# V rows gathered by 8 tokens x 16 slots, combined by 32-column matmuls in column groups

### Which function is being tuned?

```python
def peer(h, P, l):
    '''PEER: PEER_HEADS product-key retrieval heads over PEER_EXPERTS single-neuron experts.'''
    b, t, d = h.shape
    m = b * t
    x = h.reshape(m, d)
    q = (x @ P['p_w_q'][l]).reshape(m, PEER_HEADS, 2, PEER_DKEY)
    s = jnp.einsum('mhpd,hpnd->mhpn', q, P['p_sub_keys'][l]).astype(F32)
    top_s, top_i = lax.top_k(s, PEER_TOPK)
    n_cand = PEER_TOPK * PEER_TOPK
    cand_s = (top_s[:, :, 0, :, None] + top_s[:, :, 1, None, :]).reshape(m, PEER_HEADS, n_cand)
    cand_e = (top_i[:, :, 0, :, None] * PEER_NKEYS + top_i[:, :, 1, None, :]).reshape(m, PEER_HEADS, n_cand)
    best_s, best_pos = lax.top_k(cand_s, PEER_TOPK)
    expert = jnp.take_along_axis(cand_e, best_pos, axis=-1)
    gate = jax.nn.softmax(best_s, axis=-1)
    u, v = P['p_u'][l], P['p_v'][l]

    def block(args):
        xb, eb, gb = args
        act = jax.nn.gelu(jnp.einsum('pd,phkd->phk', xb, u[eb]).astype(F32)) * gb
        return jnp.einsum('phk,phkd->pd', act.astype(xb.dtype), v[eb])

    nblk = m // PEER_BLOCK
    out = lax.map(block, (x.reshape(nblk, PEER_BLOCK, d),
                          expert.reshape(nblk, PEER_BLOCK, PEER_HEADS, PEER_TOPK),
                          gate.reshape(nblk, PEER_BLOCK, PEER_HEADS, PEER_TOPK)))
    return out.reshape(b, t, d)
...
def run_trunk(x, cond, P, cache):
...
        x = x + g1 * out
        h = rms_norm(x, P['norm_ffn'][l]) * (1 + sc2) + sh2
        x = x + g2 * peer(h, P, l)
```

### Which lines change?

A V gather now takes 8 tokens with their 16 slots each, instead of one slot of 128 tokens. The indices must lie on the partitions in that order: VectorE spreads each step's 16 indices over 128 columns with a mask (`ax`), TensorE multiplies by a selector into PSUM (`slot_indices`), and VectorE copies the 16 columns out (`slots`). The weights go the same way, through a matmul to 512 columns (`slot_weights`) and one ScalarE copy (`wx`); diagonals are no longer made. The sum of a V buffer is a matmul with 32 stationary columns that writes a quarter of the partitions; `column(n)` gives the gather order, so that neighbouring gathers belong to different column groups, and matmuls of two gathers are issued in turn. One accumulator replaces two, `added` moves from step 2 to step 1 of a tile, and the last five V buffers of a stage are no longer summed by VectorE.

```diff
-DIAGS = 4
+BATCH = 2
+TL, GC = P // TOPK, 16
+VIX = 3
...
+    def column(n):
+
+        return 4 * (n % 4) + n // 4
...
                         if h == 0 and j == 0:
                             pool.wait_ge(so.mm.h, so.mm.at(2 * TILES))
+                        if j == 0:
+                            pool.wait_ge(s.vx.h, s.vx.at(h + 1))
                         if h * TOPK + j >= RING:
                             pool.wait_ge(s.vfree.h, s.vfree.at(h * TOPK + j - RING + 1))
-                        e = m.idx[:, h // PH % 2, (h % PH) * TOPK + j:(h % PH) * TOPK + j + 1]
+                        e = m.vix[:, h % VIX, column(j):column(j) + 1]
                         nc.gpsimd.indirect_dma_start(m.vr[:, b, :], None, v_flat, bass.IndirectOffsetOnAxis(ap=e, axis=0)).then_inc(s.vd[b].h, 16)
...
                 nc.vector.tensor_scalar(m.idx[:, t % 2, i * TOPK:(i + 1) * TOPK], m.ef[:, :], float(l * NK * NK), None, ALU.add).then_inc(s.ix.h, 1)
+                if g >= 2:
+                    dve.wait_ge(s.im.h, s.im.at(g - 1))
+                nc.vector.scalar_tensor_tensor(out=m.ax[:, g % 2, :].rearrange("p (a b) -> p a b", a=TL), in0=m.ef[:, :].unsqueeze(1).to_broadcast([P, TL, TOPK]),
+                                               scalar=float(l * NK * NK), in1=m.tl8[:, :].unsqueeze(2).to_broadcast([P, TL, TOPK]), op0=ALU.add, op1=ALU.mult).then_inc(s.ax.h, 1)
+
+            def slots(g):
+
+                dve.wait_ge(s.im.h, s.im.at(g + 1))
+                if g >= VIX:
+                    dve.wait_ge(s.vfree.h, s.vfree.at((g - VIX + 1) * TOPK))
+                nc.vector.tensor_copy(m.vix[:, g % VIX, :], ps[2][:, 0:GC]).then_inc(s.vx.h, 1)
 
             def added(t):
                 if t == 0:
                     dve.wait_ge(s.pgt.h, s.pgt.at(32))
-                if t < TILES - 1:
-                    dve.wait_ge(s.vfree.h, s.vfree.at((t + 1) * SLOTS))
-                    ch(nc.vector.tensor_tensor(m.junk[:, :], m.acc[t % 2], m.gate[:, cond_of(t), :], ALU.mult))
-                else:
-                    for j in range(BY_PE, TOPK):
-                        b = j % RING
-                        w = m.wt[:, t % 2, (PH - 1) * TOPK + j:(PH - 1) * TOPK + j + 1]
-                        dve.wait_ge(s.vd[b].h, s.vd[b].at(16 * (2 * (STEPS - 1) + j // RING + 1)))
-                        if j == BY_PE:
-                            ch(nc.vector.tensor_scalar(m.junk[:, :], m.vr[:, b, :], w, None, ALU.mult))
-                        else:
-                            ch(nc.vector.scalar_tensor_tensor(out=m.junk[:, :], in0=m.vr[:, b, :], scalar=w, in1=m.junk[:, :], op0=ALU.mult, op1=ALU.add))
-                    dve.wait_ge(s.vfree.h, s.vfree.at((STEPS - 1) * TOPK + BY_PE))
-                    ch(nc.vector.tensor_tensor(m.junk[:, :], m.acc[t % 2], m.junk[:, :], ALU.add))
-                    ch(nc.vector.tensor_tensor(m.junk[:, :], m.junk[:, :], m.gate[:, cond_of(t), :], ALU.mult))
+                dve.wait_ge(s.vfree.h, s.vfree.at((t + 1) * SLOTS))
+                nc.vector.tensor_tensor(m.junk[:, :], m.acc, m.gate[:, cond_of(t), :], ALU.mult).then_inc(s.accread.h, 1)
+                dve.wait_ge(s.accread.h, s.accread.at(t + 1))
                 nc.vector.tensor_tensor(x[:, t, :], x[:, t, :], m.junk[:, :], ALU.add).then_inc(s.accfree.h, 1)
                 dve.wait_ge(s.accfree.h, s.accfree.at(t + 1))
...
+                    if g == 0 and j == 2:
+                        slots(0)
+                    if g + 1 < STEPS and j == RING:
+                        slots(g + 1)
...
+                ch(nc.vector.tensor_tensor(m.wt[:, :], sm, m.gx[:, :], ALU.mult))
+                if g >= 1:
+                    dve.wait_ge(s.wm.h, s.wm.at(g))
+                nc.vector.tensor_tensor(m.aw[:, :].rearrange("p (a b) -> p a b", a=TL), m.wt[:, :].unsqueeze(1).to_broadcast([P, TL, TOPK]),
+                                        m.tl8[:, :].unsqueeze(2).to_broadcast([P, TL, TOPK]), ALU.mult).then_inc(s.wr.h, 1)
...
-                if i == 2 and t >= 1:
+                if i == 1 and t >= 1:
                     added(t - 1)
...
             scored(0, 0)
             mixed(4)
-            scored(0, 1)
+            for n in range(1, 4):
+                scored(0, n)
...
-                if g == 1:
-                    scored(0, 2)
-                    scored(0, 3)
...
-                act.wait_ge(s.wr.h, s.wr.at(g + 1))
-                for j in range(count(g)):
-                    if g * TOPK + j >= DIAGS:
-                        act.wait_ge(s.vfree.h, s.vfree.at(g * TOPK + j + 1 - DIAGS))
-                    nc.scalar.activation(m.dgb[:, j % DIAGS, :], m.ident[:, :], ACT.Copy,
-                                         scale=m.wt[:, t % 2, i * TOPK + j:i * TOPK + j + 1]).then_inc(s.dg.h, 1)
+                act.wait_ge(s.wm.h, s.wm.at(g + 1))
+                nc.scalar.activation(m.wx[:, :], ps[3][:, :], ACT.Copy).then_inc(s.wx.h, 1)
             ch.close()
...
+            def slot_indices(g):
+                if g == 0:
+                    pe.wait_ge(s.pse.h, s.pse.at(3))
+                else:
+                    pe.wait_ge(s.vx.h, s.vx.at(g))
+                pe.wait_ge(s.ax.h, s.ax.at(g + 1))
+                nc.tensor.matmul(ps[2][:, 0:GC], m.ax[:, g % 2, :], m.selc[:, :], start=True, stop=True).then_inc(s.im.h, 1)
+
+            def slot_weights(g):
+                if g == 0:
+                    pe.wait_ge(s.pse.h, s.pse.at(4))
+                    pe.wait_ge(s.spr.h, s.spr.at(16))
+                pe.wait_ge(s.wr.h, s.wr.at(g + 1))
+                nc.tensor.matmul(ps[3][:, :], m.aw[:, :], m.spread[:, :], start=True, stop=True).then_inc(s.wm.h, 1)
...
             score(0, 3)
+            slot_indices(0)
+            slot_indices(1)
...
+                if g + 2 < STEPS:
+                    slot_indices(g + 2)
+                slot_weights(g)
                 if g == 0:
                     pe.wait_ge(so.ev.h, so.ev.at(2 * TILES - 2))
-                if i == 0 and t == 1:
-                    pe.wait_ge(s.pse.h, s.pse.at(4))
-                if i == 0 and t >= 2:
-                    pe.wait_ge(s.accfree.h, s.accfree.at(t - 1))
-                o = m.acc[t % 2]
-                for j in range(count(g)):
-                    b = j % RING
-                    pe.wait_ge(s.dg.h, s.dg.at(g * TOPK + j + 1))
-                    pe.wait_ge(s.vd[b].h, s.vd[b].at(16 * (2 * g + j // RING + 1)))
+                if i == 0 and t >= 1:
+                    pe.wait_ge(s.accread.h, s.accread.at(t))
+                pe.wait_ge(s.wx.h, s.wx.at(g + 1))
+                for n0 in range(0, TOPK, BATCH):
                     for k in range(2):
-                        q = nc.tensor.matmul(o[:, k * 512:(k + 1) * 512], m.dgb[:, j % DIAGS, :], m.vr[:, b, k * 512:(k + 1) * 512],
-                                             start=(i == 0 and j == 0), stop=(i == PH - 1 and j == count(g) - 1), skip_group_check=True)
-                    q.then_inc(s.vfree.h, 1)
+                        for n in range(n0, n0 + BATCH):
+                            b, j, c = n % RING, n % 4, column(n)
+                            if k == 0:
+                                pe.wait_ge(s.vd[b].h, s.vd[b].at(16 * (2 * g + n // RING + 1)))
+                            q = nc.tensor.matmul(m.acc[32 * j:32 * j + 32, k * 512:(k + 1) * 512], m.wx[:, 32 * c:32 * c + 32], m.vr[:, b, k * 512:(k + 1) * 512],
+                                                 start=(i == 0 and n < 4), stop=(i == PH - 1 and n >= TOPK - 4), skip_group_check=True)
+                            if k == 1:
+                                q.then_inc(s.vfree.h, 1)
...
+    t["tl8"] = (i[:, None] % TL == np.arange(TL)[None]).astype(np.float32)
+    t["selc"] = (i[:, None] // TL == np.arange(GC)[None]).astype(np.float32)
+    t["spread"] = ((i[:, None, None] // TL == np.arange(GC)[None, :, None]) & (i[:, None, None] % 32 == np.arange(32)[None, None, :])).astype(np.float32).reshape(P, 512)
...
-        m.dgb = r.take(DIAGS, P)
+        m.wx = r.take(512)
...
-        m.acc = [psall[:, 0:D], psall[:, D:2 * D]]
+        m.vix = sb("vix", [P, VIX, GC], U32)
+        m.acc = psall[:, 0:D]
```

More of the change, by code:

```diff
@@ L409, in project_and_peer @@
     early = {} if out else {(TILES - 1) * PH + 1 + t: t for t in range(TILES - 1)}
-    BY_PE = TOPK - 5
-    def count(g):
-        return BY_PE if g == STEPS - 1 else TOPK
+    def column(n):
+        return 4 * (n % 4) + n // 4
     def bank(t):
@@ L422, in _ @@
         def _(sp):
+            sp.dma_start(m.spread[:, :], m.c_spread).then_inc(s.spr.h, 16)
             router_weights(m, sp, l)
@@ L568, in head @@
                 ch(nc.vector.reciprocal(m.gx[:, :], m.gx[:, :]))
-                if i == 0 and t >= 2:
-                    dve.wait_ge(s.dg.h, s.dg.at((t - 1) * SLOTS))
-                nc.vector.tensor_tensor(m.wt[:, t % 2, w], sm, m.gx[:, :], ALU.mult).then_inc(s.wr.h, 1)
+                ch(nc.vector.tensor_tensor(m.wt[:, :], sm, m.gx[:, :], ALU.mult))
```

(51 more changed lines are left out.)

### What does the profiler show before the change?

One profiled execution on the slowest core, in us unless ns is written; L12 is line 12 of the kernel. 1 busy time (PEld: TensorE's weight loads), 2 busy tenths in 40 slices (PEclk: granted clock), 3 DMA queues, 4 the chain that ended last, 5 costly groups with the idle time before them and its releaser, 6 DMA issues. The chain is left out here.

```text
span 4844.9 us, 42012 instructions
## 1 busy us (share of the span) xinstructions
PE 3902.5 (81%) x11980; PEld 1815.1 (37%) x11980; DVE 3122.0 (64%) x8296; ACT 1059.2 (22%) x2830; POOL 2751.4 (57%) x2982
## 2 busy tenths in 40 slices
PE   6786797877977878877689997788878779778777
PEld 4445552322322323322256665433323223223222
DVE  0144767777677677777346666577777776776774
ACT  2212421111111111111145554111111111111111
POOL 0112417777777777777532232067777777777776
PEclk8887999999999999999899998899999999999999
DMA  9332549999999999999901101299999999999999
GB/s 377 124 112 91 181 167 400 390 409 406 389 409 407 389 407 394 409 397 403 345 24 49 48 25 38 115 364 397 400 402 392 409 401 394 409 403 393 409 409 367
DMA packets 462545, 1508.44 MB, mean 311 GB/s; under 512 B 52994, under 2 KB 102218, under 8 KB 459516
## 3 DMA queue, kind: packets, MB, share of 16 engines
q0 software_dynamic: 372832, 1347.38, 70.6%
q1 hardware_dynamic: 87196, 141.82, 8.5%
q10 hardware_dynamic: 2304, 16.78, 0.8%
HBM read 1484.84 MB, written 20.94 MB: 311 GB/s over the span
## 5 line engine op out<-in xcount | busy, mean ns | idle before, releaser
L785 PE MATMUL psall<-work 128*128 128x512 f32 x5080 | 2425.4, 608 | 655.2 <-DMA work<-in_p_v,idx 583.6
L555 DVE CUSTOM_DVE_ANT_0 work<-work,psall 128x1024 f32<-128x1024 f32 x1280 | 1517.5, 1219 | 841.5 <-DMA work<-in_p_u,idx 841.0
L785 PEld LDWEIGHTS psall<-work 128*128 128x128 f32 x5080 | 884.7, 190 | 2188.5 <-issue 1118.7
L455 POOL DMA_INDIRECT work<-in_p_u,idx x1280 | 1220.0, 953 | 746.1 <-issue 335.1
L463 POOL DMA_INDIRECT work<-in_p_v,idx x1280 | 1222.1, 955 | 489.1 <-issue 321.1
L686 ACT ACTIVATE work<-ident,work 128x128 f32<-128x128 f32 x1270 | 483.4, 399 | 1910.6 <-PE psall L785 1878.7
L1597 PE MATMUL psall<-work 128*128 128x512 f32 x640 | 283.7, 596 | 15.3 <-ACT work L1689 11.5
L724 PE MATMUL psall<-work 128*128 128x512 f32 x640 | 278.2, 592 | 0.0
L724 PEld LDWEIGHTS psall<-work 128*128 128x128 f32 x640 | 121.6, 190 | 153.1 <-issue 153.1
L1597 PEld LDWEIGHTS psall<-work 128*128 128x128 f32 x640 | 119.3, 191 | 151.5 <-issue 151.5
L1570 POOL TENSOR_SCALAR work<-work 128x256 f32<-128x256 f32 x40 | 33.8, 844 | 240.6 <-ACT work L1681 240.6
(11 more groups left out here) (296 smaller groups left out, 3825.0 us busy)
## 6 DMA issues: line engine op xcount, KB each, us to landing
work<-in_w_ada SPq DMA_DIRECT2D x96, 384.0 KB, 5.3
work<-in_p_u,idx POOLq DMA_INDIRECT x1280, 8.1
work<-in_p_v,idx POOLq DMA_INDIRECT x1280, 8.1
work<-in_o_w_in SPq DMA_DIRECT2D x40, 512.0 KB, 7.3
work<-in_p_w_qT SPq DMA_DIRECT2D x32, 512.0 KB, 8.1
wqk_rows<-work ACTq DMA_DIRECT2D x16, 1024.0 KB, 7.7
work<-in_w_ada SPq DMA_DIRECT2D x16, 768.0 KB, 10.0
work<-wqk_rows SPq DMA_DIRECT2D x2, 6144.0 KB, 19.5
```

The source lines that it names most:

```text
L455: nc.gpsimd.indirect_dma_start(m.ur[:, b, :], None, u_flat, bass.IndirectOffsetOnAxis(ap=e, axis=0)).then_inc(s.ud[b].h, 16)
L555: nc.vector.tensor_tensor_reduce(m.ur[:, b, :], m.ur[:, b, :], m.h2p[:, :], 1.0, 0.0, ALU.mult, ALU.add, m.d16[:, j:j + 1]).then_inc(s.ufr ...
L785: q = nc.tensor.matmul(o[:, k * 512:(k + 1) * 512], m.dgb[:, j % DIAGS, :], m.vr[:, b, k * 512:(k + 1) * 512], start=(i == 0 and j == 0), ...
```

### How long did it take before?

| | |
|---|---|
| time, median of 3 runs | 4848.92 us (4846.54 to 4849.59) |
| span of the profiled execution | 4844.9 us |
| TensorE busy | 3902.5 us (81%) |
| VectorE busy | 3122.0 us (64%) |
| ScalarE busy | 1059.2 us (22%) |
| GpSimd busy | 2751.4 us (57%) |
| mean HBM traffic | 311 GB/s |
| V matmuls (L785), 5080 records | 2425.4 us busy, 608 ns each, 655.2 us idle before them |
| U products (L555), 1280 | 1517.5 us busy, 1219 ns each, 841.5 us idle before them |
| diagonals on ScalarE (L686), 1270 | 483.4 us busy, 399 ns each |

### What was expected?

The gathers were taken to bound the expert stage. From 4849 us, minus 52 for the dips, plus 54 for late starts, minus 6 at the end gave 4845, taken as 4843 us; range 4812 to 4882.

### Faster or slower?

The kernel now needs 1.5% more time.

The changed kernel took 4919.72 us (median of 4 runs, 4916.18 to 4923.73) against 4847.73 us for the kernel before on the same chip: a ratio of 1.015, 95% interval 1.0136 to 1.0164. It is 72 us slower. The forecast was 4843 us with a range of 4812 to 4882.

The account below looks back on a forecast made before the run.

Parts of the forecast that it names:

- What bounds the stage: Expert stage: the gathers bind, moving 411 GB/s in undisturbed 14 us windows; their number and bytes stay, so this floor stays.
- The start: Start of each layer's expert stage: first V gather leaves 27 us later, behind the last two scores; 54 us for two layers.
- The dips: Two steps per tile where next-tile scores fill TensorE and traffic falls to 297 and 343 GB/s; overlapping column groups save 52 us.
- The size of what could be won: Over 1,420 us, mean 401 against 411 GB/s: about 34 us lost, some 3 from VectorE's longer gaps; 26 us per layer recoverable.
- VectorE's new operations: Expert stage steps: VectorE gets three short operations a step, covered by its waits for U rows; no time counted.
- the clock: TensorE's clock might fall between the pairs, but the long score runs still have room; no time counted.
- the tail: End of each layer's stage: faster pairs and a shorter VectorE tail save about 3 us a layer, 6 in all.
- relieving ScalarE: Expert stage: the diagonals leave ScalarE; no time counted for it.
- The other side: Strongest slower case: column groups do not overlap, dips stay, only late starts count, 4893 us; chance of slower 0.30.

### Why was the prediction wrong?

**The cause.** The change made the kernel 72 us slower, and most of it because it delays the start of the expert stage in both layers. VectorE stops after two U rows until slot indices come that TensorE makes only behind the last two router scores, and ScalarE copies those scores before the exponentials of the first step. In layer 0 GpSimd issues no gather for 36.54 us. With both orders put right (and the weights made ahead of the indices in every step), the changed kernel took 4860.9 instead of 4919.7 us; with that delay put into the kernel before and nothing else, that one took 4898.7 us, 52.5 us more.

**What bounds the stage: right.** I said that the gathers do, at 411 GB/s, and that this floor does not move. The changed kernel moves 410 GB/s in its undisturbed windows.

**The start: right in place and size.** The forecast had 27 us a layer, 54 in all, because slot indices stand in TensorE's order behind two scores. The first V gather left 24.8 us later in layer 0 and 26.7 us later within the stage of layer 1. Put into the kernel before by itself the delay cost 52.5 us; the edit that took it out gave 59, a few us of which may be the weights' new place. The forecast missed one of the two roads by which the start is delayed: with the slot indices alone made early, VectorE still stood 17.35 us behind ScalarE's copies of the scores, and the kernel took 4885.3 us.

**The dips: wrong, and this is the step that failed.** The sentence was that with two column groups at once "the V matmuls take about half their time and most of the loss goes: 26 us per layer, 52 in all". The matmuls did get faster, more than I said: after the scores, 32 records took 3.66 us instead of 14.00. The loss did not go; the two dips of a tile moved 292 and 267 GB/s, after 297 and 343, and GpSimd's waits at the 16 score steps grew from 67.5 to 80.6 us. Instead of the 52 us forecast, nothing was won. I read a TensorE that was busy for 14.00 of 14 us as one that is too slow. But the gathers waited for one event, the release of the first V buffer after the scores, and that time holds 14 us of scores, the weights and one buffer or pair, not the buffers behind it. Two runs show it. With the overlap of column groups taken out, so that 48 records took 17.73 us, the changed kernel took 4916.0 us, within the uncertainty of its 4919.7, and those waits came to 77.0 us; against a kernel with overlap at nearly the same clock it was 7 us slower, also within the uncertainty. With the overlap left in and the scores put among the V matmuls, it took 4873.2 us, 47 us less, and the dips were gone.

**The size of what could be won was too large as well.** I took 34 us a layer as lost, from 401 GB/s against 411, gave 3 of them to VectorE's longer gaps and 26 of the rest to the dips, and got 52 us in all. The kernel before with its scores spread out took 4823.6 us, 22 us less, and its mean rose only from 401 to 403 GB/s: most of the missing bandwidth was not in the dips. GpSimd's longer waits for TensorE fell by 69 us there, from 77.2 to 8.1, while those for VectorE rose by 52 us, from 55.6 to 107.5. I also gave each of the two score steps 64 extra records; the timeline shows 32, 64 in the two together.

**The remaining 13 to 15 us.** With its start freed, the changed kernel is still at 1.0032 of the kernel before. With the scores spread as well, its variant without overlap stands at 0.9952, and the kernel before with spread scores at 0.9953. So these microseconds disappear together with the dips. The trace offers a reason: the first V gather after the scores leaves later, 3.72 us against 3.23 in each of the sixteen score steps, which is 8 us (in the changed kernel 3.94, 11 us), behind a matmul and a ScalarE copy of the weights. The pair has no part in it, as single buffers have 3.94 us too. That is read from the traces and not tested by itself. VectorE's new operations are a second candidate: 44 us more of such work cost 12 us, the change brought about 60 us of it, and GpSimd's waits over 1.5 us behind VectorE are 31 with 83.7 us in the kernel with the freed start, against 20 with 55.6 us before. How much is whose stays open.

**ScalarE, the clock and the tail.** I counted nothing for relieving ScalarE, and no run shows a gain from it. The clock did fall, from 1.00 to 0.93 in the middle of layer 0; with V buffers taken one at a time it stood at 0.99 and the kernel took 4908.6 us, which the intervals do not separate from 4919.7. With start freed and scores spread, single buffers were about 5 us faster than pairs on the same chip, at a clock of 1.00 instead of 0.92. The forecast counted neither. The tail gave about 1 us a layer where 3 were forecast.

**The other side.** My strongest way to a slower kernel had the right terms, the late starts without the gain from the dips, and named 4893 us (its own terms, 4849 + 54 - 6, give 4897). That is still 23 to 27 us below the 4919.7 measured, and the range ended at 4882. It gave the wrong reason, that column groups would not overlap. They overlapped, and it made no difference that the runs can show.

### What carries over to other kernels?

Where a ring of buffers feeds from an in-order queue, ask how long it is from the last release of one step to the first release of the next, not how busy the engine is in between. A long block of other work belongs among the buffers, not ahead of them; moving the scores brought 47 us in the changed kernel and 22 in the kernel before, where matmuls three times as fast brought nothing that the runs can show. A gain read from missing bandwidth is an upper bound: 69 us of waits taken from one engine came back as 52 us of waits for another. When an operation is added whose result the first step needs, look up where it stands in each engine's program at the start of the stage, ScalarE's copies included. The two repairs in one (the start freed, the scores among the V buffers), with one buffer at a time, took the changed kernel to 4813.7 us, 0.9935 (0.9918 to 0.9951) of the kernel before; the scores alone, spread in the kernel before, gave 0.9953 (0.9936 to 0.9970) with far less code.

### What did the runs show of the hardware?

Matmuls of 32 stationary columns overlap across column groups without being issued in pairs. Eight waiting buffers, 32 records of 128x512 float32, took 3.66 us when issued in pairs and 4.73 us one buffer after another with neighbours in other groups. With neighbours in the same group a record took 0.37 us, some 12 us for 32. Against neighbours in the same group that is 3.2 times faster in pairs and 2.5 times without, both more than the forecast of two. The Trainium skill, "TensorEngine Tiling (Array Packing)", section "Key Properties", says that different tiles can execute weight loads and matmuls in parallel; the traces agree.

TensorE was busy for 949 of the 1,420 us from 900 to 2320 with pairs, 1074 with single buffers and 1145 before, and the granted clock in that stretch was 0.93 with pairs, 0.99 with single buffers and 1.00 before, that is, it stood at the lower of its two levels for part of the time. The Trainium skill, "TensorE: Matmul & The Clock Gate", section "What's actually happening", says that the throttled state is the default and activity releases it; the traces agree, with the lower mean where TensorE was busy less. What the clock costs in the kernel's time no run here shows by itself, since the pairing changed with it.
